# A hybrid mixer layer on eight cores: order of the first loads, and a last tile by halves

### What is the reference?

```python
h = RMSNorm(x) * pre_w
P = h @ W_in                       # xc, B, C, gate_c | x_p, gate_p | q, gate_a
y_c = B * conv3_causal(C * xc)
y_p = scale * grouplinear(mean_w(x_p) - x_p)       # windows 2, 4, 8, 16
y_a = softmax(q k^T / 8) v         # k, v from RMSNorm(mem) @ w_kv
y = concat(y_c*silu(gate_c), y_p*silu(gate_p), y_a*silu(gate_a)) @ W_out
out = x + RMSNorm(y) * post_w
```

### What was edited?

w_in's loads no longer wait for the first x tile. Tiles 2 and 3 of the second x chunk are issued from ScalarE's queue. TensorE issues 12, 6, 6 and 6 identity products (128x128 by 128 columns, into a bank that is not yet in use) behind the four groups of the first transposes. The first blocks wait for their bank one by one. All eight evictions of the first turned chunk are on VectorE (four were on ScalarE). The last output tile is computed half by half, with two square sums; in the last chunk the product with the post weight no longer waits for the rstd, and the last tile is finished and stored in halves.

```diff
+WARM = [12, 6, 6, 6]
@@ TensorE
             def first_transposes():
+                spare = PL[("in", FIRST[0], 0)][0]
                 for i in range(4):
                     ...
+                    for _ in range(WARM[i]):
+                        e.matmul(ps[:, spare, 0:128], lhsT=ident_b[:], rhs=ident_b[:], start=True, stop=True)
             def first_blocks():
-                bs = [take(("in", name, 0)) for name in FIRST]
+                bs = [PL[("in", name, 0)][0] for name in FIRST]
                 ...
                     for name, b in zip(FIRST, bs):
+                        if kb == 0:
+                            take(("in", name, 0))
+            def last_out_proj():
+                b = take(("y", NCH - 1, 3))
+                for half in range(2):
+                    for n, kb in enumerate([3, 4, 5, 6, 7, 0, 1, 2]):
+                        ins = e.matmul(ps[:, b + half, :], lhsT=YT[(NCH - 1) % 2][:, kb, 384:512],
+                                       rhs=w_out_sb[:, kb, half * 512:(half + 1) * 512], start=(n == 0), stop=(n == KB - 1))
+                    ins.then_inc(s_fill[b + half])
@@ ScalarE
+            def last_post_norm():
+                b = filled(("y", NCH - 1, 3))
+                sumsq(ps[:, b, :], junk[:, 0:512], ss_y[:, 3:4])
+                e.activation(out=ln_m[:, 0:1], in_=ss_y[:, 3:4], func=AF.Identity, bias=eps_col[:], scale=1.0 / D).then_inc(s_ln)
+                b = filled(("y_right",))
+                sumsq(ps[:, b, :], junk[:, 512:1024], ss_m[:, 0:1])
+                ...
+                e.activation(out=ln_y[:, 3:4], in_=ss_m[:, 0:1], func=AF.Ln, bias=ln_m[:, 0:1], scale=1.0 / D).then_inc(s_ln)
+                e.activation(out=rstd_y[:, 3:4], in_=ln_y[:, 3:4], func=AF.Exp, scale=-0.5).then_inc(s_rsy)
-            read_out(("params",))
-            transposed(0, 1)
-            transposed(0, 3)
+            for i in range(2, 4):
+                e.wait_ge(s_hb, i + 1)
+                e.dma_start(out=xin[i][:], in_=x_d[(4 + i) * 128:(5 + i) * 128, :]).then_inc(s_x[i], 16)
@@ VectorE
+            def last_post(i):
+                ...
+                if i < 3:
+                    e.tensor_tensor(out=tpost[:]..., in0=ps[:, b:b + 2, :], in1=postw_bc[:]..., op=ALU.mult).then_inc(s_read[b])
+                    e.wait_ge(s_rsy, t + 1)
+                    e.scalar_tensor_tensor(out=xin[i][:], in0=tpost[:], scalar=rstd_y[:, i:i + 1], in1=xin[i][:],
+                                           op0=ALU.mult, op1=ALU.add).then_inc(s_res)
+                else:
+                    # the same two steps on columns 0:512 and 512:1024
+                    ...
-            transposed(0, 0)
-            transposed(0, 2)
+            for pr in range(4):
+                transposed(0, pr)
@@ GpSimd
-            e.wait_ge(s_x[0], 16)
             for n, (a, z) in enumerate(SLABS):
                 ...
@@ SyncE
-            load_x(1)
+            load_x(1, 2)
...
-            store(NCH - 1, 3)
+            for half in range(2):
+                e.wait_ge(s_res, 4 * NCH + half)
+                cols = slice(half * 512, (half + 1) * 512)
+                e.dma_start(out=rows(out_d, 4 * NCH - 1)[:, cols], in_=xin[3][:, cols]).then_inc(s_st[3], 16)
```

More of the change, by code:

```diff
@@ L130, in psum_plan @@
                 ring_pair(s)
+                if s == ("y", nch - 1, 3):
+                    b = plan[s][0] + 1
+                    plan[("y_right",)] = (b, filled[b] + 1, [None], (b, read[b] + 1))
             else:
@@ L473, in _ @@
                     attn_out(s[1], s[2])
+                elif s == ("y", NCH - 1, 3):
+                    last_out_proj()
                 elif s[0] == "y":
@@ L526, in post_norm @@
                 rstd(ln_y, ss_y, rstd_y, i, i + 1, s_rsy)
[L528 to L533, removed]
+            def last_post_norm():
+                b = filled(("y", NCH - 1, 3))
+                sumsq(ps[:, b, :], junk[:, 0:512], ss_y[:, 3:4])
+                e.wait_ge(s_sq, nsq[0])
+                e.activation(out=ln_m[:, 0:1], in_=ss_y[:, 3:4], func=AF.Identity, bias=eps_col[:],
+                             scale=1.0 / D).then_inc(s_ln)
+                nln[0] += 1
+                b = filled(("y_right",))
+                sumsq(ps[:, b, :], junk[:, 512:1024], ss_m[:, 0:1])
+                e.wait_ge(s_sq, nsq[0])
+                e.wait_ge(s_ln, nln[0])
+                read_out(("y", NCH - 2, 3))
+                e.activation(out=ln_y[:, 3:4], in_=ss_m[:, 0:1], func=AF.Ln, bias=ln_m[:, 0:1], scale=1.0 / D).then_inc(s_ln)
+                nln[0] += 1
+                e.wait_ge(s_ln, nln[0])
+                e.activation(out=rstd_y[:, 3:4], in_=ln_y[:, 3:4], func=AF.Exp, scale=-0.5).then_inc(s_rsy)
             def gate(name, c):
@@ L716, in _ @@
                 post_norm(c - 1, 3)
-            for i in range(4):
+            for i in range(3):
                 post_norm(NCH - 1, i)
+            last_post_norm()
         @block.vector
@@ L888, in post @@
                 read_out(("y", c, i))
[L889 to L892, removed]
+                e.wait_ge(s_xr[i], 16 * (c + 1))
+                e.tensor_tensor(out=xr[i][:], in0=tpost[:], in1=xr[i][:], op=ALU.add).then_inc(s_res)
+            def last_post(i):
+                t = 4 * (NCH - 1) + i
+                b = PL[("y", NCH - 1, i)][0]
+                e.wait_ge(s_sq, 4 * NCH + 2 + t + 1)
+                e.wait_ge(s_res, t)
+                if i < 3:
+                    e.tensor_tensor(out=tpost[:].rearrange("p (a f) -> p a f", a=2), in0=ps[:, b:b + 2, :],
+                                    in1=postw_bc[:].rearrange("p (a f) -> p a f", a=2), op=ALU.mult).then_inc(s_read[b])
+                    read_out(("y", NCH - 1, i))
+                    e.wait_ge(s_rsy, t + 1)
+                    e.scalar_tensor_tensor(out=xin[i][:], in0=tpost[:], scalar=rstd_y[:, i:i + 1], in1=xin[i][:],
+                                           op0=ALU.mult, op1=ALU.add).then_inc(s_res)
+                else:
+                    e.tensor_tensor(out=tpost[:, 0:512], in0=ps[:, b, :], in1=postw_bc[:, 0:512], op=ALU.mult).then_inc(s_read[b])
+                    e.wait_ge(s_sq, 4 * NCH + 2 + t + 2)
+                    e.tensor_tensor(out=tpost[:, 512:1024], in0=ps[:, b + 1, :], in1=postw_bc[:, 512:1024],
+                                    op=ALU.mult).then_inc(s_read[b + 1])
+                    read_out(("y", NCH - 1, 3))
+                    e.wait_ge(s_rsy, t + 1)
+                    e.scalar_tensor_tensor(out=xin[3][:, 0:512], in0=tpost[:, 0:512], scalar=rstd_y[:, 3:4],
+                                           in1=xin[3][:, 0:512], op0=ALU.mult, op1=ALU.add).then_inc(s_res)
+                    read_out(("y_right",))
+                    e.scalar_tensor_tensor(out=xin[3][:, 512:1024], in0=tpost[:, 512:1024], scalar=rstd_y[:, 3:4],
+                                           in1=xin[3][:, 512:1024], op0=ALU.mult, op1=ALU.add).then_inc(s_res)
             consts()
@@ L967, in _ @@
             for i in range(4):
-                post(NCH - 1, i)
+                last_post(i)
         @block.gpsimd
@@ L1004, in filled, with load_x @@
                 e.wait_ge(s_fill[b], full)
-            def load_x(c):
-                for i in range(4):
+            def load_x(c, n=4):
+                for i in range(n):
                     if c > 0:
@@ L1061, in _ @@
                     store(c - 1, i)
-            store(NCH - 1, 3)
+            for half in range(2):
+                e.wait_ge(s_res, 4 * NCH + half)
+                cols = slice(half * 512, (half + 1) * 512)
+                e.dma_start(out=rows(out_d, 4 * NCH - 1)[:, cols], in_=xin[3][:, cols]).then_inc(s_st[3], 16)
             for i in range(4):
-                e.wait_ge(s_st[i], 16 * NCH)
+                e.wait_ge(s_st[i], 16 * (NCH + i // 3))
     return nc
```

### Where does the old version spend its time?

How to read it: one execution, slowest core, us unless ns; L and a number is a source line. 1 busy time by engine, 2 the same in 40 slices (tenths; PEclk the granted TensorE clock), 3 DMA queues, 4 the chain that set the end, 5 groups by cost and what they waited for, 6 DMA issues and landing times.

```text
span 493.0 us, 8083 instructions; the slowest of 8 cores (491.0 to 493.0 us)
## 1 busy us (share of the span) xinstructions
PE 466.7 (95%) x2289; PEld 208.2 (42%) x2289; DVE 332.3 (67%) x495; ACT 272.8 (55%) x530; POOL 34.8 (7%) x85
## 2 busy tenths in 40 slices
PE   1779999999999999999999999999999999999993
PEld 1335654334444344443444344443444344443441
DVE  3222488498878578973888467873898467743975
ACT  5463775694653666456643756456734743456252
POOL 6800010010001000000001000000001000000000
PEclk9989999999999999999999999999999999999998
DMA  8999999519419911891139611791139111611124
GB/s 198 211 180 207 162 180 237 189 26 157 163 48 185 313 55 43 170 293 52 77 91 217 214 43 44 156 307 51 58 102 200 70 44 43 176 39 44 44 90 167
DMA packets 44989, 65.85 MB, mean 134 GB/s; under 512 B 27801, under 2 KB 30994, under 8 KB 44946
## 3 DMA queue, kind: packets, MB, share of 16 engines
q1 hardware_dynamic: 39536, 56.40, 40.0%
q0 software_dynamic: 5360, 8.91, 12.3%
q10 hardware_dynamic: 50, 0.01, 0.0%
HBM read 51.16 MB, written 16.78 MB: 138 GB/s over the span
## 4 chain that ended last, share of the span: by engine, by line
PE 84%; DVE 6%; DMA 5%; issue 3%; ACT 2%; DVEq 0%; SPq 0%; ACTq 0%
PE ps_all L342 55%; PE ps_all L443 21%; DMA xin<-x 5%; PE ps_all L408 2%; PE ps_all L420 2%; PE ps_all L426 1%; DVE ta L862 1%; DVE ta L856 1%; DVE tpost L885 1%; DVE ta L850 1%; PE ps_all L326 1%; ACT junk L498 1%; ACT xr L636 0%; PE ps_all L365 0%; DVE U L845 0%
## 5 line engine op out<-in xcount | busy, mean ns | idle before, releaser
L342 PE MATMUL ps_all<-xT,w_in_sb 128*128 128x512 bf16 x1352 | 302.8, 379 | 0.2 <-DVE xT L779 0.2
L342 PEld LDWEIGHTS ps_all<-xT,w_in_sb 128*128 128x128 bf16 x1352 | 129.1, 98 | 161.0 <-issue 15.3
L443 PE MATMUL ps_all<-w_out_sb,YT 128*128 128x512 bf16 x512 | 115.0, 379 | 1.1 <-DVE tpost L885 1.1
L885 DVE SCALAR_TENSOR_TENSOR tpost<-ps_all,rstd_y,postw_bc 128x1024 f32<-128x1024 f32 x32 | 41.0, 1282 | 71.0 <-ACT rstd_y L506 71.0
L443 PEld LDWEIGHTS ps_all<-w_out_sb,YT 128*128 128x128 bf16 x512 | 49.4, 98 | 61.9 <-issue 3.3
L498 ACT ACTIVATE junk<-ps_all 128x1024 bf16<-128x1024 f32 x32 | 32.7, 1023 | 69.6 <-PE ps_all L443 69.6
L826 DVE SCALAR_TENSOR_TENSOR sB<-sA,wcol 128x525 f32<-128x525 f32 (+1 forms) x48 | 36.5, 760 | 5.4 <-DVE sA L822 0.5
L498 ACT ACTIVATE junk<-xin 128x1024 bf16<-128x1024 f32 x32 | 33.7, 1054 | 11.3 <-DMA xin<-x 10.1
L892 DVE TENSOR_TENSOR xr<-tpost,xr 128x1024 f32<-128x1024 f32 x28 | 34.3, 1225 | 7.0 <-DVE tpost L885 5.0
L772 DVE TENSOR_SCALAR hb<-xin,rstd_in 128x1024 bf16<-128x1024 f32 x32 | 22.5, 751 | 20.8 <-ACT rstd_in L506 20.8
L493 ACT ACTIVATE E<-ps_all 128x512 bf16<-128x512 f32 x64 | 35.0, 608 | 0.0
(11 more groups left out here) (85 smaller groups left out, 361.9 us busy)
## 6 DMA issues: line engine op xcount, KB each, us to landing
xin<-x SPq DMA_DIRECT2D x32, 512.0 KB, 9.5
xr<-x SPq DMA_DIRECT2D x28, 512.0 KB, 12.0
out<-xr SPq DMA_DIRECT2D x28, 512.0 KB, 2.7
w_in_sb<-w_in POOLq DMA_DIRECT2D x8, 288.0 KB, 45.3
out<-xin SPq DMA_DIRECT2D x4, 512.0 KB, 2.6
w_in_sb<-w_in POOLq DMA_DIRECT2D x8, 224.0 KB, 13.6
w_in_sb<-w_in POOLq DMA_DIRECT2D x8, 192.0 KB, 28.1
w_out_sb<-w_out POOLq DMA_DIRECT2D x5, 256.0 KB, 63.6
```

The costliest lines, as they stand in the source:

```text
L342: ins = e.matmul(ps[:, b, :], lhsT=weights(name, kb), rhs=xT[c % 2][:, kb, :], start=(kb == 0), stop=(kb == KB - 1))
L443: ins = e.matmul(ps[:, b + half, :], lhsT=YT[c % 2][:, kb, i * 128:(i + 1) * 128], rhs=w_out_sb[:, kb, half * 512:(half + 1) * 512], start ...
L885: e.scalar_tensor_tensor(out=tpost[:].rearrange("p (a f) -> p a f", a=2), in0=ps[:, b:b + 2, :], scalar=rstd_y[:, i:i + 1], in1=postw_bc[: ...
```

### How fast was the old version?

| what | before |
|---|---|
| median of 3 runs | 494.33 us (493.86 to 494.93) |
| profiled execution, its own time | 494.53 us |
| its span, slowest core (cores 491.0 to 493.0) | 493.0 us |
| TensorE matmuls busy | 466.7 us (95%) |
| VectorE busy | 332.3 us (67%) |
| ScalarE busy | 272.8 us (55%) |
| DMA moved | 65.85 MB, mean 134 GB/s |

### Faster or slower?

About level: a run takes 0.34% more time than it did.

The changed kernel takes 496.09 us (median of 6 runs, 495.68 to 496.99); the kernel before, on the same chip, 494.52 us (6 runs). The ratio is 1.0034, with a 95% interval of 1.0022 to 1.0046: 1.7 us slower by the ratio. The profiled execution took 495.88 us, its span on the slowest core 494.3 us (before 493.0); the mean over the eight cores is 493.5 us (before 492.0).

A forecast was written before the change was run, and what follows sets the result against it. TensorE was taken to bound the kernel from 75 us on, so only its start and what follows its last product could move the end: 494.3 - 3.2 (start) - 1.5 (end) = 489.6 us, range 487.0 to 493.3.

The forecast's parts named there:

- delays the first x by a similar amount, which the stall can absorb: At the start: w_in asked for 3.5 us earlier delays the first x by about 2 us, absorbed by TensorE's 30.5-34 us stall.
- the start as 3.2 us gained: TensorE's start: second x landing 3 us sooner, plus 0.2 us from less halved clock at 34 to 40 us.
- its strongest rival: At the start: w_in takes bandwidth, first and second x slip 3.5 us; 496.3 us; chance of slower 0.12.
- Fills at most 2 us: First 5 us, DMA engines 0.59 busy: asking for w_in 3.5 us earlier fills at most 2 us of idle time.
- Two queues raise the second x's share; landing at 28 us: Second x's loads: two queues raise its share against w_in, so it lands at 28 us, 3 us sooner.
- are worth about nothing: At the start: identity products and banks taken singly only make TensorE reach the same wait earlier; alone about nothing.
- The end, 1.5 us: After the last product: 0.5 us from the square sum, 1.1 us from half-width VectorE operations, less 0.1 us for crowding.

### Why was the prediction wrong: the second x is asked for behind the first?

**Main cause.** w_in's loads, issued at 1.8 us instead of 5.1 us, share the DMA engines with the first x (the first chunk's four tiles), and TensorE's last long wait at the start, for the second x, hangs on x alone. The line that lets w_in go at once, put alone into the kernel before, costs 1.6 us (ratio 1.0033, interval 1.0018 to 1.0047). Taken out of the changed kernel alone, it turns 1.0034 into 0.9956 (0.9941 to 0.9971), which is faster than before. ScalarE gets the last tile of the first x at 15.1 us instead of 12.3 (mean of the cores). The second x is asked for when the first has landed, and each tile only when the tile in its buffer has been scaled, so it comes late too. TensorE's wait for it ends at 36.8 instead of 34.05 us on the slowest core. After 40 us TensorE's waits add up to only 2 to 3 us on every core of either kernel, so there is almost nothing in which to catch up. The same line also lets w_kv and w_out, which follow in GpSimd's queue, go 4 us sooner; their share in the loss was not measured.

**The step that failed: "delays the first x by a similar amount, which the stall can absorb".** The prediction read the stall of TensorE at 30.5 to 34 us as slack for anything ahead of it. It is slack for TensorE's products, which need the first x; it is none for the second x, whose transfers are released by the first x. The delay of the first x, 2.8 us, goes around the stall, into what ends it: in its sum the prediction counted the start as 3.2 us gained (3.0 for an earlier second x, 0.2 for the clock), and TensorE's wait ended 2.8 us later. The prediction named this way as its strongest rival, with 496.3 us, and gave slower a chance of 0.12; the kernel before already had the release, in SyncE's wait for the first x ahead of the second. That the rival's time is so near the 496.09 us measured is in part luck: it counted a slip of 3.5 us where 2.9 us (mean of the cores) was measured, and had neither the split's gain nor the norms that took it back.

**"Fills at most 2 us" of idle DMA time: it filled nothing.** In the first 5 us the DMA engines were 0.56 busy before and after (mean of the eight cores). From 5 us on they are 0.95 to 1.15 busy on the slowest core of either kernel until the second x is in, and until 30 us each core moved the same 6.2 MB. With no more data moved, an earlier request only changes who is served first, and here it favoured the weights, which were not the last to be waited for.

**"Two queues raise the second x's share; landing at 28 us" missed what follows the landing.** The prediction took the tile that lands last 3 us sooner and TensorE's wait with it. With w_in late, two queues instead of one did bring the tile that ScalarE waits for last 3.2 us sooner (its norm starts at 26.8 instead of 30.0 us, mean of the cores). But the other queue's tiles have landed by then, and three norms of 1.77 us follow one another where one used to follow: 3.5 us more. TensorE's wait ended at 33.2 instead of 32.8 us, and the ratios, 0.9956 and 0.9967, don't tell the two apart. With w_in at once it is the same exchange: that tile's norm starts at 30.3 us with two queues and 32.2 with one, and the wait ends at 36.6 and 35.1 us (ratios 1.0034 and 1.0018).

The Trainium skill, in "DMA: Bandwidth & Descriptors", section "Issuing engines are not separate DMA queues", says that issuing from several engines saves only the issue time, since all run on the same 16 DMA engines. The trace agrees: with w_in at once, the DMA share from 17 to 22 us is 1.02 with one queue and 1.03 with two (means of the cores). The Trainium skill, on the same page, section "Queues, rings and completion order", says that a DMA engine takes turns between the queues that have work. That fits tiles of two queues that come in side by side, and a first x that slips once w_in is queued; no run here shows the turns themselves.

**Identity products and banks one by one "are worth about nothing": right.** The first 49 products take 12.0 instead of 12.9 us (mean of the cores), and the time so won only goes into TensorE's wait for the second x. With both load changes undone, and these parts kept, the ratio is 0.9967; with the new end alone it is 0.9958.

**The end, 1.5 us: right.** From the last product to the end it takes 6.0 us instead of 7.75 (mean of the cores); alone the new end gave a ratio of 0.9958 (interval 0.9943 to 0.9974, 1.3 to 2.8 us).

**What adds up and what doesn't.** As means of the cores, 2.9 us lost in the wait and 0.4 us between the wait and the last product, less 1.75 us gained at the end, is 1.5 us, against 1.7 measured. How much of the loss the split adds to the early w_in stays open: with w_in at once, two queues and one were measured on different chips, each against its own runs of the kernel before (1.0034 and 1.0018, intervals that overlap), and the same start differs by up to 1 us from one chip to another. Norms taken in the order of landing gave 1.0022, which settles it no better.

### What carries over to other kernels?

Where the DMA engines are already full, as here from 5 us on, do not expect an earlier request to move more data; ask which transfer the first long wait ends on, and keep others from being queued beside it or beside anything that releases it. Before calling a wait slack for a delay, follow the delay to what ends that wait. A load that is split over queues should land in the order in which its reader takes the pieces, and its last piece should leave little work behind it.

### What did the runs show of the hardware that was not expected?

The clock that TensorE is granted after a wait differs from core to core, and the changed kernel came off worse. In the 6 us behind the wait for the second x, none of its eight cores had the full clock (0.54 to 0.74); before, two of eight had it, and with w_in waiting again seven (1.00; the eighth 0.72). In the changed kernel the cores stand still once, for 4.4 to 5.7 us; with w_in waiting again they stand still for 3.4 to 5.8 us in two to four pieces, the last of them 1.0 to 2.7 us. The rows of one core each, the changed kernel first, then the eighth core of the kernel where w_in waits:

```profile
36.83 1.01 PE L315 MATMUL ps_all<-ident_b,hb 128*128 128x128 bf16 x8 [5.70 <-DVE hb L805]
37.63 3.19 PE L336 MATMUL ps_all<-xT,w_in_sb 128*128 128x512 bf16 x7
```

```profile
34.48 2.63 PE L336 MATMUL ps_all<-xT,w_in_sb 128*128 128x512 bf16 x7
36.90 2.25 PE L315 MATMUL ps_all<-ident_b,hb 128*128 128x128 bf16 x24
```

The eight transposes behind the wait take 1.01 us in the first and 0.61 us in the second, and the seven products behind them 3.19 and 2.63 us. Ahead of its last wait the second kernel did seven such products in 1.67 us, the pace of the higher level (2.4 GHz); 3.19 us is near twice that, the pace of the lower (1.2 GHz), and 2.63 us lies between. The granted clock of 34 to 40 us is 0.57 in the first kernel and 0.72 in the second. It does not tell the whole pace, though: in the kernel before, TensorE's first products took 5 us for 12 (17 to 22 us) at a granted clock of 1.00.

Waits in pieces do not always keep the clock: with both load changes undone they come in pieces too, and five of eight cores fell (0.50 to 0.73). So these runs show the fall, and no rule for it. It can be the 0.4 us that the changed kernel lost between the wait and its last product; that is not shown.
